# Loads of the retention stage in another order: one output tile a step, the samples' second gates in the third step, the other loads in their order of use

## The chip, the cores and the metric

One core of one Trainium2 chip runs the whole program. The metric is the device time of one execution in microseconds (us); the time before is the median of 3 runs.

## What is computed

The reference is one inference step of a two-layer decoder for a prompt of 1024 tokens and 8 samples of 8 tokens. Layer 0 is stick-breaking attention beside HGRN2, layer 1 is multi-scale retention. The change lies in layer 1, so that is what is shown, cut:

```python
def retention_chunk_scan(q, k, v, log_gamma, s0, chunk):
    ...
    def step(S, inp):
        qc, kc, vc = inp
        o_inter = jnp.einsum('bhtk,bhkv->bhtv', qc, S) * q_decay
        scores = jnp.einsum('bhtk,bhsk->bhts', qc, kc) * intra_decay[None]
        o_intra = jnp.einsum('bhts,bhsv->bhtv', scores, vc)
        S_new = chunk_decay * S + jnp.einsum('bhsk,bhsv->bhkv', kc * k_decay, vc)
        return S_new, o_inter + o_intra

def odd_mixer(h, pos, w_in, w_out, s0, chunk):
    q, k, v, g = jnp.split(h @ w_in, SPLITS_ODD, axis=-1)
    ...
    o, s_new = retention_chunk_scan(q, k, v, log_gamma, s0, chunk)
    o = rms_norm(o).reshape(b, t, W_C) * jax.nn.silu(g.astype(f32))
    return o.astype(h.dtype) @ w_out, s_new
```

There are 4 heads with keys of 256 and values of 512. The prompt is scanned in 8 chunks of 128 tokens; each sample has a state of its own (256x512 for each head) that is read, used and written back. The layer's result is added to its input y1 and is the output.

## The kernel before, in words

The program is written engine by engine: each engine has its own stream of instructions, and semaphores tie them together. Its stages follow one another: projection into layer 0, attention, HGRN2, the output projection of layer 0 merged with the projection into layer 1 (`project_in_now`, tiles named odd_), and last `retention_out` (tiles named rt_), which is retention and its output projection in one loop. The change is in `retention_out`, in the stream of SyncE (SP), which issues nearly all of the stage's loads and stores.

The loop has NSTEP = 32 steps, n = 8 h + c for head h and chunk c. In step n TensorE (PE) does, in this order: the chunk's output o(n) (three products L2333, and four L2442 with the state), the state's increase u(n) (six L2333), the scores and turned keys of step n + 2 (`scores(n + 2)`, L2341 and L2343), the turning of the gated result of step n - 1 (L2354), in each fourth step the outputs of four samples (`sample_outputs`, L2367 and L2371), the increase of one sample's state (`sample_states(n - 1)`, L2387, which for the first eight needs the stacked keys and values), and the output projection of chunk n - 2 (`product_out`, 24 products L2410), whose result VectorE (DVE) adds to the tile y(t) of y1 (`add`, L2629).

Who needs what of SP's loads:

- q(n) and k(n) (L2184, 128 KB each, tile ahead_place): `scores(n)`, so two steps ahead of n. Three buffers each; those of steps 0 to 2 are loaded ahead by `Ahead.load`, and q(n + 3), k(n + 3) are issued at the top of SP's step n.
- v(n) (L2188, 256 KB) and g(n) (L2192, 256 KB, the gate, tile rt_g): ScalarE's `prepare(n)` (L2493) and DVE's `gate` (L2594) of step n. g(n + 3) is issued after SP's wait for the gate of step n.
- s0 (L2196, 512 KB, tile rt_s, four buffers): the sample's state, for `sample_states` on DVE and, all four of a group, for `sample_outputs` in step 2.
- gs (L2201, tile rt_g_s, four issues of 64 KB): the gates of one group of four samples; group 0 is used in step 2 (`gate(unit_of["samples", 0])`), group 1 in step 6.
- raw (L2205, 512 KB): rows of the output weights; two of head 0's four come from `Ahead.load`, the other two from `load_raw(0)`. ScalarE rounds them in step 1 (L2527), DVE and GpSimd take the rest (L2604, L2282, `split_weights`).
- y(t) (L2208, 512 KB for a prompt tile, tiles rt_y and ahead_raw): only `add(0, t)`, two steps after step t.

SP's stream is in program order, so a wait in it holds back all that stands behind. Its waits that matter here: for the split of v (`v_split`), for the gate of the same step (`gated`), and in `store_samples` for DVE's new sample state (`s1_done`).

Beside SP, ScalarE and GpSimd issue small copies from one place of SBUF to another: for each of the first eight steps three of `rt_v_stack` (64 KB each, L2533) and three of `rt_k_stack` (32 KB each, L2288). They are what `sample_states` on PE waits for.

Of the kernel before, what the change touches and what calls it, by code (L numbers as in the profile page):

```python
# [79 lines left out]
def rows_of(t):  # L80
    return P if t < NT - 1 else TS
# [1973 lines left out]
def retention_out(nc, ahead, q_fm, k_fm, v_tm, g_tm, state_in, state_prompt, state_samples, mix_fm, consts, weight, x_of, y_of):  # L2055
# [6 lines left out]
    with nc.cleanup_on_exit(), ExitStack() as ctx:  # L2062
# [3 lines left out]
        NCH, J, R = TP // P, DK // P, DV // P  # L2066
        NGRP, SEQS = 2, NS // 2
# [94 lines left out]
        def qd_until(n):  # L2162

            return n - n // NCH
# [14 lines left out]
        @block.sync  # L2179
        def _(sp):  # L2180
            def load_qk(n):
                h, c = divmod(n, NCH)
                for dst, src in ((q, q_cols), (k, k_cols)):
                    sp.dma_start(dst[:, n % NQ], src[h, :, c]).then_inc(qk_in[n % NQ], 16)  # L2184

            def load_v(n):
                h, c = divmod(n, NCH)
                sp.dma_start(v[:, n % NV], v_rows[c * P:c * P + P, h]).then_inc(v_in[n % NV], 16)  # L2188

            def load_g(n):  # L2190
                h, c = divmod(n, NCH)
                sp.dma_start(g[:, n % NV], g_rows[c * P:c * P + P, h]).then_inc(g_in[n % NV], 16)  # L2192

            def load_s0(n):
                h, c = divmod(n, NCH)
                sp.dma_start(s0[c % SEQS][:], state_in[c, h].rearrange("(j k) v -> k j v", k=P)).then_inc(s0_in[c % SEQS], 16)  # L2196

            def load_gs(h, grp):
                at = TP + grp * ROWS
                for s in range(SEQS):  # L2200
                    sp.dma_start(g_s[s * ROWS:(s + 1) * ROWS, grp, :], g_rows[at:at + ROWS, h]).then_inc(gs_in[grp], 16)  # L2201

            def load_raw(h):
                for r in range(0 if h else 2, R):
                    sp.dma_start(raw_of(h, r), w_rows[:, h * R + r, :]).then_inc(raw_in[r], 16)  # L2205

            def load_y(t):
                sp.dma_start(y[t][0:rows_of(t)], x_of(t)).then_inc(y_in[t], 16)  # L2208

            def store_samples(m):  # L2210
                h, c = divmod(m, NCH)
                sp.wait_ge(s1_done, J * (m + 1))
                sp.dma_start(state_samples[c, h].rearrange("(j k) v -> k j v", k=P), s1[m % 2]).then_inc(s1_left[m % 2], 16)

            load_s0(0)
            load_g(0)
            for x in ahead.left_tm:
                sp.wait_ge(x, LEFT)
            load_raw(0)
            load_g(1)  # L2220
            load_s0(1)
            for n in range(NSTEP):
                h, c = divmod(n, NCH)
                if n + NQ < NSTEP:
                    sp.wait_ge(kt_done, n + 1)
                    sp.wait_ge(qd_done, qd_until(n))
                    load_qk(n + NQ)
                if n + NV < NSTEP:
                    sp.wait_ge(v_split, n + 1)
                    load_v(n + NV)  # L2230
                    if n == 0:
                        load_g(2)
                        load_s0(2)
                        load_s0(3)
                        load_y(0)
                        load_gs(0, 0)
                        load_y(1)
                        load_gs(0, 1)
                    sp.wait_ge(gated, unit_of["step", n] + 1)
                    load_g(n + NV)  # L2240
                if c == NCH - 1:
                    sp.wait_ge(state_done, J * (n + 1))
                    sp.dma_start(state_prompt[h].rearrange("(j k) v -> k j v", k=P), state[:]).then_inc(state_left, 16)
                if n:
                    store_samples(n - 1)
                    if (n - 1) % SEQS and n + 3 < NSTEP:
                        sp.wait_ge(o_done, unit_of["samples", (n - 1) // SEQS] + 1)
                        for x in (n + 2, n + 3) if (n - 1) % SEQS == 1 else (n + 3,):
                            load_s0(x)
                if n < NCH - 3:  # L2250
                    if n == 1:
                        sp.wait_ge(w_split_d, R // 2)
                        sp.wait_ge(w_split_p, R // 2)
                    load_y(n + 2)
                if n == NCH - 1:
                    for seq in range(NS):
                        sp.wait_ge(stacked[seq], NSTACK)
                        sp.wait_ge(stacked_k[seq], NSTACK)
                    load_y(NT - 1)
                    load_y(NT - 2)  # L2260
                if n % SEQS == 3 and h + 1 < HC:
                    sp.wait_ge(gated, unit_of["samples", n // SEQS] + 1)
                    load_gs(h + 1, n // SEQS % NGRP)
                if c == NCH - 1 and h + 1 < HC:
                    sp.wait_ge(w_split_d, R // 2 * (h + 1))
                    sp.wait_ge(w_split_p, R // 2 * (h + 1))
                    load_raw(h + 1)
            store_samples(NSTEP - 1)
            for h, t in outs[-NT:]:
                sp.wait_ge(added, 2 * out_of[h, t] + 2)  # L2270
                sp.dma_start(y_of(t), y[t][0:rows_of(t)]).then_inc(y_left, 16)
            sp.wait_ge(state_left, 16 * HC)
            for i in range(2):
                sp.wait_ge(s1_left[i], 16 * NSTEP // 2)
            sp.wait_ge(y_left, 16 * NT)
# [203 lines left out]
        def _(act):  # L2479
# [30 lines left out]
            def round_mix(m):  # L2510
                kind, n = units[m]
                if kind == "step" and n >= 2:
                    act.wait_ge(full, 2 * out_of[(n - 2) // NCH, (n - 2) % NCH] + 2)
                elif kind == "samples" and n >= NGRP:
                    act.wait_ge(full, 2 * out_of[n // NGRP - 1, NT - 1] + 2)
                hi, _, src = parts_of(m)
                act.wait_ge(tr_done, m + 1)
                nc.scalar.copy(hi, src).then_inc(m_rounded, 1)
# [298 lines left out]
```

## Time and profile before

| | |
|---|---|
| median of 3 runs | 2087.53 us (2085.12 to 2088.31) |
| the profiled execution | 2085.59 us |
| its span in the trace | 2083.8 us |
| PE busy in the span | 1893.4 us (91%) |
| DVE, ScalarE, GpSimd busy | 860.5, 522.4 and 596.6 us |
| HBM read and written | 176.10 MB and 81.40 MB |
| mean granted TensorE clock | 0.949 of full speed |
| `retention_out` on PE | from 1652.33 us to the end |

Times in the trace are us from the span's start. PE's time is a chain of stages; the retention stage takes the last 431 us of it. A row that names DMA shows what a load or store moved and how long it took from its issue to its landing; SPq is the queue of instructions of SyncE. The granted clock is a share of full speed: 1.00 is 2.4 GHz and 0.50 is 1.2 GHz.

### The profile page before, as it was taken

Reading aid. Unit: us, or ns where it says so; the run is one execution under the profiler, and the core shown is the slowest. Engines: PE = TensorE matmul, PEld = TensorE weight load, DVE = VectorE, ACT = ScalarE, POOL = GpSimd, SP = SyncE. Lnnn points to the kernel's source line nnn. Section 1 sums busy time; section 2 is a strip of 40 time slices with the busy share of each in tenths; the row PEclk is TensorE's granted clock in tenths of the full one; section 3 lists DMA queues with packets and bytes.
Section 4 is the critical chain, followed back from the end, with each engine's and each line's share of the span. In section 5 each row is a group of like instructions: output and inputs, shape, how many; then the busy total and the mean of one; then the engine's idle time right before and its main releaser. Section 6 shows DMA issues by size and latency. Waiting matters only on the chain. (4 is left out here: it accounts for less than half of the span.)

```text
span 2083.8 us, 31335 instructions
## 1 busy us (share of the span) xinstructions
PE 1893.4 (91%) x11538; PEld 1518.7 (73%) x11538; DVE 860.5 (41%) x1480; ACT 522.4 (25%) x1133; POOL 596.6 (29%) x532
## 2 busy tenths in 40 slices
PE   6999999967787787596999999999999879999998
PEld 5788998944454454474889998888888747777776
DVE  4551000047787445783444442111000245656564
ACT  5210110145665433242420000000111223323231
POOL 3332222025565201513043222222331142212130
PEclk9999999978988898698999999999999979999999
DMA  4233232152243264615533323222224377665643
GB/s 150 88 104 109 90 110 91 48 166 73 70 120 101 72 195 144 211 65 176 173 115 95 94 84 109 89 86 86 91 93 143 121 196 221 202 191 167 210 137 137
DMA packets 210238, 261.57 MB, mean 126 GB/s; under 512 B 24260, under 2 KB 150916, under 8 KB 209860
## 3 DMA queue, kind: packets, MB, share of 16 engines
q1 hardware_dynamic: 154436, 199.53, 31.1%
q10 hardware_dynamic: 53680, 55.14, 8.1%
q0 software_dynamic: 2000, 5.25, 0.8%
q8 instruction: 80, 1.31, 0.3%
q14 instruction: 42, 0.34, 0.1%
HBM read 176.10 MB, written 81.40 MB: 124 GB/s over the span
## 5 line engine op out<-in xcount | busy, mean ns | idle before, releaser
L440 PE MATMUL odd_bank<-odd_w_hi,odd_h_hi 128*128 128x512 f32 x576 | 224.1, 389 | 0.0
L440 PE MATMUL odd_bank<-odd_w_lo,odd_h_hi 128*128 128x512 f32 x576 | 224.1, 389 | 0.0
L440 PE MATMUL odd_bank<-odd_w_hi,odd_h_lo 128*128 128x512 f32 x512 | 199.2, 389 | 0.0
L388 POOL CAST odd_w_hi<-ahead_raw 128x1024 fp32r<-128x1024 f32 x48 | 51.4, 1071 | 334.5 <-PE odd_bank L440 312.7
L440 PE MATMUL odd_bank<-odd_h_hi,odd_w_hi 128*128 128x362 f32 (+1 forms) x384 | 126.7, 330 | 1.8 <-POOL odd_w_lo L390 1.8
L440 PE MATMUL odd_bank<-odd_h_lo,odd_w_hi 128*128 128x362 f32 (+1 forms) x384 | 126.7, 330 | 0.0
L440 PE MATMUL even_bank<-even_h_hi,even_w_lo 128*128 128x362 f32 (+1 forms) x384 | 126.0, 328 | 0.0
L440 PE MATMUL even_bank<-even_h_hi,even_w_hi 128*128 128x362 f32 (+1 forms) x384 | 125.9, 328 | 0.0
L440 PE MATMUL even_bank<-even_h_lo,even_w_hi 128*128 128x362 f32 (+1 forms) x384 | 125.8, 328 | 0.0
L440 PE MATMUL odd_bank<-odd_h_hi,odd_w_lo 128*128 128x362 f32 (+1 forms) x384 | 125.6, 327 | 0.0
L440 PEld LDWEIGHTS odd_bank<-odd_w_hi,odd_h_hi 128*128 128x128 f32 x576 | 108.1, 188 | 22.5
L440 PEld LDWEIGHTS odd_bank<-odd_w_lo,odd_h_hi 128*128 128x128 f32 x576 | 108.1, 188 | 22.4
L440 PE MATMUL even_bank<-even_w_hi,even_h_hi 128*128 128x512 f32 x288 | 113.6, 395 | 5.9 <-DVE even_head_n L787 4.4
L390 POOL TENSOR_TENSOR odd_w_lo<-ahead_raw,odd_w_hi 128x1024 fp32r<-128x1024 f32 x48 | 115.8, 2414 | 3.8
L440 PE MATMUL even_bank<-even_w_lo,even_h_hi 128*128 128x512 f32 x288 | 112.8, 392 | 0.0
L440 PEld LDWEIGHTS odd_bank<-odd_w_hi,odd_h_lo 128*128 128x128 f32 x512 | 96.1, 188 | 19.9
L1091 POOL CAST ap_k_hi<-first_place 128x512 fp32r<-128x512 f32 (+3 forms) x96 | 48.5, 505 | 197.5 <-DVEq L1232 132.9
L2410 PE MATMUL rt_y<-rt_w_hi,rt_m_hi 128*128 128x512 f32 x256 | 103.3, 403 | 0.0
L440 PE MATMUL even_bank<-even_w_hi,even_h_lo 128*128 128x512 f32 x256 | 100.4, 392 | 0.0
L388 POOL CAST even_w_hi<-even_raw 128x1024 fp32r<-128x1024 f32 x32 | 34.1, 1064 | 231.1 <-PE even_bank L440 192.4
L2410 PE MATMUL rt_y<-rt_w_hi,rt_m_lo 128*128 128x512 f32 x256 | 100.0, 390 | 0.0
L2410 PE MATMUL rt_y<-rt_w_lo,rt_m_hi 128*128 128x512 f32 x256 | 99.7, 390 | 0.0
(333 smaller groups left out, 4083.4 us busy)
## 6 DMA issues: line engine op xcount, KB each, us to landing
ahead_raw<-in_w_in_odd SPq DMA_DIRECT2D x48, 512.0 KB, 3.9
even_raw<-in_w_in_even SPq DMA_DIRECT2D x32, 512.0 KB, 3.8
k_page<-in_cache_k SPq DMA_DIRECT2D x64, 256.0 KB, 3.1
v_page<-in_cache_v SPq DMA_DIRECT2D x64, 256.0 KB, 3.1
rt_s<-in_state_ret SPq DMA_DIRECT2D x32, 512.0 KB, 5.2
v_tm<-odd_shared ACTq DMA_DIRECT2D x64, 128.0 KB, 2.0
g_tm<-odd_shared ACTq DMA_DIRECT2D x64, 128.0 KB, 1.9
ahead_place<-v_tm SPq DMA_DIRECT2D x32, 256.0 KB, 5.2
```

The source lines that it names most:

```text
L388: nc.gpsimd.tensor_copy(hi, r).then_inc(w_hi_done, 1)
L390: nc.gpsimd.tensor_tensor(lo, r, hi.bitcast(F32), ALU.subtract).then_inc(w_split, 1)
L440: mm = pe.matmul(out, stationary, moving, start=(j == 0), stop=(j == len(pairs) - 1))
L1091: nc.gpsimd.tensor_copy(k_hi[:, m, lo:NQ], sums[:, i % NX, lo:NQ]).then_inc(carry_hi, 1)
L2410: mm = pe.matmul(yp[half][:], a[:, r, :], b[:, r, cols], start=(r == 0 and j == 0), stop=(r == R - 1 and j == len(ops) - 1))
```

## The change

It moves loads in SP's stream and changes nothing else. Ahead of the loop, the wait for the stores of the layer before comes first, then g(0), s0(0) and g(1); s0(1) and `load_raw(0)` move into step 0. In step 0, after v(3), come `load_raw(0)`, g(2), s0(1) to s0(3) and the gates of group 0. The tiles y(0), y(1) and the gates of group 1 leave step 0. The tile y(t) is now issued in step t + 1, for t = 0 to 6 (before: y(0) to y(2) in step 0, y(n + 2) in steps 1 to 4), and the gates of group 1 in step 2. The wait for the split weights, which must stand before y(3), moves from step 1 to step 4. No load is added or taken away.

```diff
-            load_s0(0)
-            load_g(0)
             for x in ahead.left_tm:
                 sp.wait_ge(x, LEFT)
-            load_raw(0)
+            load_g(0)
+            load_s0(0)
             load_g(1)
-            load_s0(1)
             for n in range(NSTEP):
                 h, c = divmod(n, NCH)
                 if n + NQ < NSTEP:
                     sp.wait_ge(kt_done, n + 1)
                     sp.wait_ge(qd_done, qd_until(n))
                     load_qk(n + NQ)
                 if n + NV < NSTEP:
                     sp.wait_ge(v_split, n + 1)
                     load_v(n + NV)
                     if n == 0:
+                        load_raw(0)
                         load_g(2)
-                        load_s0(2)
-                        load_s0(3)
-                        load_y(0)
+                        for x in range(1, SEQS):
+                            load_s0(x)
                         load_gs(0, 0)
-                        load_y(1)
-                        load_gs(0, 1)
                     sp.wait_ge(gated, unit_of["step", n] + 1)
                     load_g(n + NV)
...
-                if n < NCH - 3:
-                    if n == 1:
+                if 1 <= n < NCH:
+                    if n == 4:
                         sp.wait_ge(w_split_d, R // 2)
                         sp.wait_ge(w_split_p, R // 2)
-                    load_y(n + 2)
+                    load_y(n - 1)
+                if n == 2:
+                    load_gs(0, 1)
```

The first place is SP's queue from v(3) to k(4), the load that `scores(4)` needs. Names are the tile written and the tensor read; `rt_y<-in_w_out_odd` is the raw weights of head 0, `rt_y<-y` a tile of y1. Before:

```order
L2188 DMA ahead_place<-v_tm 128x512
L2192 DMA rt_g<-g_tm 128x512
L2196 DMA rt_s<-in_state_ret 128x2x512 x2
L2208 DMA rt_y<-y 128x1024
L2201 DMA rt_g_s<-g_tm 32x512 x4
L2208 DMA rt_y<-y 128x1024
L2201 DMA rt_g_s<-g_tm 32x512 x4
L2192 DMA rt_g<-g_tm 128x512
L2208 DMA rt_y<-y 128x1024
L2184 DMA ahead_place<-q_fm 128x256
L2184 DMA ahead_place<-k_fm 128x256
```

With the change:

```order
L2188 DMA ahead_place<-v_tm 128x512
L2205 DMA rt_y<-in_w_out_odd 128x1024 x2
L2192 DMA rt_g<-g_tm 128x512
L2196 DMA rt_s<-in_state_ret 128x2x512 x3
L2201 DMA rt_g_s<-g_tm 32x512 x4
L2192 DMA rt_g<-g_tm 128x512
L2184 DMA ahead_place<-q_fm 128x256
L2184 DMA ahead_place<-k_fm 128x256
```

Three tiles of y1 and one set of sample gates no longer stand ahead of k(4); the raw weights and one sample state now stand behind v(3) and not ahead of q(3).

The second place is SP's queue from the store of the first sample's state (SP's step 1) to the loads at the end of step 2. Before:

```order
L2213 DMA out_ret_sample<-rt_s 128x2x512
L2208 DMA ahead_raw<-y 128x1024
L2184 DMA ahead_place<-q_fm 128x256
L2184 DMA ahead_place<-k_fm 128x256
L2188 DMA ahead_place<-v_tm 128x512
L2192 DMA rt_g<-g_tm 128x512
L2213 DMA out_ret_sample<-ahead_place 128x2x512
L2196 DMA rt_s<-in_state_ret 128x2x512 x2
L2208 DMA ahead_raw<-y 128x1024
```

With the change:

```order
L2213 DMA out_ret_sample<-rt_s 128x2x512
L2208 DMA rt_y<-y 128x1024
L2184 DMA ahead_place<-q_fm 128x256
L2184 DMA ahead_place<-k_fm 128x256
L2188 DMA ahead_place<-v_tm 128x512
L2192 DMA rt_g<-g_tm 128x512
L2213 DMA out_ret_sample<-ahead_place 128x2x512
L2196 DMA rt_s<-in_state_ret 128x2x512 x2
L2208 DMA rt_y<-y 128x1024
L2201 DMA rt_g_s<-g_tm 32x512 x4
```

The y loads stand at the same two places, but they are now y(0) and y(1), used one step after their issue, where before they were y(3) and y(4); the gates of group 1 have come in behind y(1).

## Rows read from the trace of the kernel before

**Rows 1.** The chain of waits, its longest pieces around the stage's start: start, us, what.

```profile
1672.14 18.66 DMA ahead_place<-k_fm
...
1699.03 5.66 PE rt_y L2410 x24
...
1709.59 0.66 PE rt_u L2387 x2
```

**Rows 2.** The timeline of PE: start, us, line, operation, and in brackets the idle time before.

```profile
1667.49 0.60 PE L2354 MATMUL rt_tr<-ahead_place,rt_og 128*128 128x128 f32 x4
1673.93 1.19 PE L2387 MATMUL rt_u<-rt_v_stack,rt_k_stack 24*128 24x512 f32 x2 [5.84 <-issue]
...
1690.85 1.22 PE L2341 MATMUL rt_sckt<-ahead_place 128*128 128x128 f32 x4 [8.99 <-DMA ahead_place<-k_fm]
```

**Rows 3.** Waits of PE from 1700 to the end, the whole answer: waiting and releasing instruction, us, times, longest.

```profile
PE rt_tr L2354 <- DVE rt_ms L2599: 0.2, 1, 0.2
```

**Rows 4.** Timeline of SP, loads and stores in order of their issue.

```profile
1653.14 0.84 SPq L2205 DMA_DIRECT2D rt_y<-in_w_out_odd  x2
...
1659.74 2.08 SPq L2201 DMA_DIRECT2D rt_g_s<-g_tm  x4
...
1662.96 5.02 SPq L2201 DMA_DIRECT2D rt_g_s<-g_tm  x4
...
1672.14 1.45 SPq L2184 DMA_DIRECT2D ahead_place<-k_fm  x1
...
1718.19 0.52 SPq L2208 DMA_DIRECT2D rt_y<-y  x1
```

**Rows 5.** DMA issues in narrow windows (k(4), y(0), y(5), stacked keys early, later): KB each, us to landing.

```profile
ahead_place<-k_fm SPq DMA_DIRECT2D x1, 128.0 KB, 18.7
...
rt_y<-y SPq DMA_DIRECT2D x1, 512.0 KB, 20.8
...
rt_y<-y SPq DMA_DIRECT2D x1, 512.0 KB, 6.2
...
rt_k_stack<-rt_y POOLq DMA_DIRECT2D x3, 32.0 KB, 7.1
...
rt_k_stack<-rt_y POOLq DMA_DIRECT2D x3, 32.0 KB, 4.0
```

**Rows 6.** Busy time by stretch: length, engines' busy us, PEclk, DMA share, GB/s.

```profile
1652.00:1665.00 13.00, 10.22 (x57) 7.88 (x58) 8.33 (x17) 8.58 (x17) 5.46 (x7) 0.87 0.86 297
1668.00:1672.00 4.00, 0.09 (x1) 0.00 (x0) 1.95 (x5) 2.36 (x7) 3.99 (x7) 0.81 1.07 253
1672.00:1676.00 4.00, 2.07 (x4) 1.32 (x5) 2.03 (x4) 2.48 (x4) 2.79 (x5) 0.50 1.07 185
```

**Rows 7.** The same columns: two stretches at the low clock, and work of the same kind later.

```profile
1743.07:1747.67 4.60, 4.60 (x37) 1.79 (x36) 2.54 (x7) 2.18 (x5) 1.28 (x1) 1.00 0.40 99
1690.85:1699.03 8.18, 8.18 (x37) 3.26 (x37) 1.76 (x5) 2.46 (x6) 3.48 (x5) 0.57 0.45 144
1673.93:1681.82 7.89, 7.89 (x15) 4.20 (x15) 7.00 (x6) 5.14 (x9) 6.60 (x4) 0.57 1.08 170
1728.05:1731.85 3.80, 3.80 (x15) 2.45 (x15) 1.35 (x2) 1.19 (x4) 0.74 (x1) 1.00 1.00 306
```

**Rows 8.** Timelines of GpSimd and DVE: stacked keys, a gate, the split of the weights, a state.

```profile
1662.94 1.58 POOL L2288 DMA_DIRECT2D rt_k_stack<-rt_y  x3 [1.86 <-DVE rt_y L2645]
...
1664.28 0.75 DVE L2594 SCALAR_TENSOR_TENSOR rt_og<-rt_o,rt_rs,rt_g 128x512 f32<-128x512 f32 x1 [0.77 <-ACT rt_rs L2508]
...
1677.14 3.37 DVE L2604 TENSOR_TENSOR rt_w_lo<-rt_y,rt_w_hi 128x1024 fp32r<-128x1024 f32 x1
1681.19 1.38 DVE L2657 SCALAR_TENSOR_TENSOR rt_state<-rt_state,rt_u 128x512 f32<-128x512 f32 x2 [0.68 <-PE rt_u L2333]
```

**Rows 9.** Timeline of DVE around the addition of output tile 2: the adds, and the next state.

```profile
1727.00 0.68 DVE L2629 TENSOR_TENSOR rt_y<-rt_y 128x512 f32<-128x512 f32 x1
...
1731.20 1.38 DVE L2657 SCALAR_TENSOR_TENSOR rt_state<-rt_state,rt_u 128x512 f32<-128x512 f32 x2 [2.42 <-PE rt_u L2333]
```

## The prediction

> **What bounds the kernel now.** I read the chain of waits first. From 1699.03 us to the end it runs over PE alone, and the list of PE's waits after 1700 us has a single entry of 0.2 us [rows 1, 3]: there PE is the bound, nothing that the loads do is felt, and work that starts earlier ends earlier by as much. Ahead of it stands one long piece of another kind: 18.66 us for the load of k(4), from its issue at 1672.14 to 1690.8 us [rows 1]. PE's timeline says what that costs: 8.99 us idle before `scores(4)`, and before it 5.84 us idle from 1668.09 (1667.49 + 0.60) to 1673.93, ahead of `sample_states(0)`, which needs the stacked keys and values of sample 0 [rows 2]. "issue" as the releaser only says that the profile shows none; DVE's state was there, so I take the copies into the stack, of which the keys are issued last, at 1662.94 us [rows 8].
>
> Why is k(4) so late? SP's queue holds 3 tiles of y1 (512 KB each) and the gates of group 1 (256 KB) ahead of it, none of them needed before step 2. Their issue was itself held up: four small loads took 5.02 us to issue where the four of group 0 had taken 2.08 [rows 4]; SP waited for room, so k(4) was not only behind in the queues but also issued late. The stretches show the DMA engines full (share about 1) and the rate falling from 297 GB/s to 253 and 185 while it lasts [rows 6]. y(0) took 20.8 us to land, where a tile of the same size took 6.2 us later on [rows 5].
>
> The third cost is the clock. PE idles from 1668.09 us, and the granted clock reads 0.81 in 1668 to 1672 and 0.50 behind [rows 6]; after the second idle time it is low again. The stretch 1673.93 to 1681.82 took 7.89 us; the same work later takes 0.66 + 3.80 = 4.46 us (0.66 for the two L2387 [rows 1], 3.80 for o and u [rows 7]). The stretch 1690.85 to 1699.03 took 8.18 us; the same work in step 6 takes 4.60 us [rows 7].
>
> **The change, part by part.**
>
> *Three y tiles and one set of gates out of step 0.* Counted from the stage's first issue up to and with k(4), SP asked for 6912 KB before: 4 s0, 4 g, 2 raw and 3 y tiles, q, k and v of step 3, 8 small gates, q and k of step 4. Now it is 1536 + 256 KB less, 5120 KB or 5.24 MB. To that I add 0.2 MB of tables and half of three steps' stacks, 0.4 MB: 5.9 MB. At the 297 GB/s of 1652 to 1665 [rows 6] this is 20 us, so k(4) lands near 1672; at 253 GB/s, the rate one stretch later, it is 23 us, near 1675. It can be issued as soon as `gated` of step 0 lets SP go on, that is when DVE's row of 1664.28 us ends, 1665.0 [rows 8], and no longer 1672.14. I take 1674.
>
> *Does PE then wait for it?* `scores(4)` comes 4.5 us of work (at full clock) behind `sample_states(0)`. If that starts at T, k(4) is wanted at T + 4.5 or later.
>
> *T, the stack of sample 0.* Bounds: no wait at all, 1668.1; no gain, 1673.9. The nearest rows: its key copies took 7.1 us in the median of three, and 4.0 us for the ones of 1712.76 us, when the queues are short [rows 5]. In the changed kernel the queues are full till about 1668 and then drain, so I take a value between, T = 1670.5.
>
> *The clock.* It fell by 2 to 3 us into the idle time before, and 1668.1 to 1670.5 is about as long; so I count the fall, with the loss of the first low stretch: 7.89 - 4.46 = 3.4 us. Bounds are 0 and 3.4 + 3.6 = 7.0.
>
> *The sum.* Work from T to the first L2410: 0.66 + 3.80 + 4.60 = 9.1 us, and 3.4 for the clock: 1670.5 + 12.5 = 1683.0, and 0.5 for waits of under a microsecond, 1683.5. Before it was 1699.03. **The gain is 15.5 us.** By terms: 9.0 for k(4), 3.4 of the 5.84 for the stack, 3.6 for the clock in the second low stretch, less 0.5.
>
> *What is late next.* A floor lies near: `sample_states(1)` needs DVE's state of step 2, and that stands on DVE behind the split of the weights, whose last piece ended at 1680.51 us [rows 8]. With 1.38 for the state and 0.66 for the products it allows the first L2410 at 1682.5, or up to 2 us earlier if ScalarE issues its own copies faster. That caps the gain at 16.5 to 18.5 us, whatever T is.
>
> *raw, s0 and g in another order.* The raw weights are issued near 1657 and no longer at 1653.14 us [rows 4], behind 1.5 MB and not behind 0.75; they land near 1665, and ScalarE reads them at 1675. s0(1) to s0(3) are issued before 1660, wanted near 1678. g(0) is issued after the same stores as raw(0) was, by 1653 at the latest, wanted at 1664. The wait for these stores now stands ahead of s0(0), too; it had passed by 1653.1, since raw(0) stood behind it, and costs at most 1 us, in cover. Nothing for all of these; without cover each would cost its own lateness, a few us at most.
>
> *y(t) one step after t.* y(0) is issued after the first sample's store, near 1677, on short queues: 6.2 us as in the later row makes 1683, wanted by DVE near 1688. For the others the row of 1718.19 us is the same place in step 3, where y(2) will be issued: it landed at 1724.4, and DVE adds y(2) at 1727.00 [rows 4, 5, 9], 8.8 us after the issue. Even an add that is late holds nobody at first: DVE idles 2.42 us before its next state [rows 9]. So nothing, with about 5 us of cover. In step 7, y(6) stands ahead of y(8) and y(7), with 3 to 4 us of cover.
>
> *Gates of group 1* are issued in step 2 and wanted in step 6: nothing.
>
> The profiled execution took 2085.6 us, so the sum gives 2070.1. The median of the three runs shown is 1.9 above that execution; I give the time against it: **2072.0 us**.
>
> **The rivals.**
>
> *B, the stack is no earlier and the clock falls as before.* The copies of ScalarE and GpSimd go through queues of their own. If the DMA engines serve the queues in turn, a shorter SP queue does not bring them forward as long as it isn't empty, and it isn't till 1668. Then T stays at 1673.9, the low stretch stays, and the gain is 9.0 us for k(4), plus 3.6 if the clock then holds: 2078.5 to 2074.9. For it: the stack's copies slow down with the rate, not with their place [rows 5, 6]. Against: with y out of the way the engines have drained by the time they land. The Trainium skill, "DMA: Bandwidth & Descriptors", section on queues, rings and completion order, says that each DMA engine goes round robin between the rows of queues that it has work for, a packet at a time. By this rule the sum would be B's 2074.9; the 7.1 against 4.0 us of the key copies show that they do slow down beside a full SP queue, and can't show by what depth.
>
> *C, k(4) still binds.* The rate fell to 185 GB/s beside the same stacks. If they, and not the y tiles, are the cause, then of the 5.9 MB about 2.0 are left at 1665 (13 us at 297 GB/s have moved 3.9), which is 11 us at 185 GB/s; and with its old 18.7 us from an issue at 1666 k(4) lands at 1685. So it lands between 1676 and 1685, and at the late end the gain is 1690.8 - 1685 = 6 us, 2081.5, a little over the bound of what can be measured.
>
> *D, slower.* The tiles y(t) become late: DVE's `add` stands in program order ahead of the next state, and PE's next chunk needs both. That decides from a landing of 8.8 + 2.4 = 11.2 us after the issue. In each of the eight steps of head 0 every us beyond costs one; at the 20.8 us that y(0) took before [rows 5] it is 9.6 x 8 = 77 us less the 15.5, some 2149 us. To come out slower by 4 us it takes 13.6 us a tile. Against it: 6.2 us in the very place, on queues that the change leaves alone there.
>
> *E, more than the sum.* T near 1668 and a clock that holds: the cap, 18.5 us, 2069.0.
>
> **How the numbers follow.** Forecast 0.58 (its own range 2069 to 2074.5), B 0.27, C 0.08, D 0.03, E 0.04. Time: the forecast's, 2072.0. The range from 2066.5 (the cap, from the lowest run, 2085.1) to 2078.0 takes in E, the forecast and most of B. About 0.2%, or 4 us, is what a measurement of this kernel can tell from no change. Faster by over 0.2%: forecast, B, E and half of C, 0.93; within 0.2%: the rest of C, 0.04; slower: D, 0.03.
>
> **What would show it.** In the profile after: k(4) issued by 1667 and landed by 1676; no idle time of PE over 2 us at `scores(4)`; the idle time before the first L2387 at 2 to 3 us (at 5.8 it is B); the first L2410 between 1682 and 1685; one low stretch of the clock and not two; y tiles landing in 5 to 8 us and no wait of PE after 1700. A long load at the head of the chain again would be C. Wrong outright: a first L2410 after 1690, or waits of DVE for y in every step.

## The result, and the profile after

| | before | changed |
|---|---|---|
| median (20 runs each) | 2085.64 us (2081.68 to 2093.60) | 2079.59 us (2069.37 to 2086.78) |
| ratio | | 0.9967, 95% interval 0.9953 to 0.9981 |
| the profiled execution, its span | 2085.59, 2083.8 us | 2084.83, 2083.0 us |
| start of `retention_out` on PE | 1652.33 us | 1654.17 us |
| from there to the end | 431.5 us | 428.8 us |

The kernel is faster, by 6 of the 15.5 us that were forecast. The time is just above the upper end of the range, 2078.0. The profiled execution is one of the slower ones and shows a gain of 2.7 us in the stage; three more profiles of the same kernel, among the experiments, show what the faster ones do.

From here on, moments in the stage are given from its start on PE, with a plus sign, since the start itself lies anywhere from 1649 to 1660 us from one profile to the next. k(4) landed at +38.5 us before, and the forecast's moments were +18.2 for T, +21.7 for k(4) and +31.2 for the first L2410. The changed source is two lines shorter, so L2410 is now L2408, L2341 is L2339, L2387 is L2385.

The chain of waits of the changed kernel still has the load of k(4) as its longest piece, and it took as long as before [rows 1], though 1792 KB less stood ahead of it:

```profile
1666.11 0.76 DVE rt_og L2592
1666.89 0.35 SPq L2192
...
1667.35 1.32 SPq L2184
1668.67 0.04 issue
1668.71 18.51 DMA ahead_place<-k_fm
```

The issue came at +14.5 and no longer at +19.8, right behind the gate, as forecast; the landing is at +33.0 and not at +21.7. PE's timeline shows the two idle times [rows 2]:

```profile
1676.74 1.19 PE L2385 MATMUL rt_u<-rt_v_stack,rt_k_stack 24*128 24x512 f32 x2 [6.80 <-issue]
1687.27 1.01 PE L2339 MATMUL rt_sckt<-ahead_place 128*128 128x128 f32 x3 [2.77 <-DMA ahead_place<-k_fm]
```

The second shrank from 8.99 to 2.77 us. The first did not shrink, it grew from 5.84 to 6.80: the stack of sample 0 came at +22.6, before at +21.6. The stretches (columns as in [rows 6]) show the rate at +6 to +9 us (first row) and the clock afterwards:

```profile
1660.17:1663.17 3.00, 0.97 (x5) 0.45 (x3) 3.00 (x6) 1.93 (x6) 1.41 (x1) 1.00 0.86 215
1676.00:1680.00 4.00, 3.26 (x6) 1.99 (x7) 3.08 (x4) 4.00 (x5) 2.31 (x3) 0.50 0.81 161
1687.27:1700.30 13.03, 13.03 (x46) 6.54 (x47) 3.61 (x7) 3.05 (x8) 3.47 (x5) 0.50 0.48 135
```

The last row is the size of the clock's part. The 2.77 us of idle time were followed by 13 us of work at 0.50, 1.2 GHz, 6.5 us more than it takes at full speed. The kernel before had a low stretch as long (granted clock 0.51 from 1683.90 to 1697.50 us), but half of it lay in the 8.99 us of idle time, and it cost 3.6 us of work [rows 7]. So of the 6.2 us that the wait gave back, the clock took 2.9 and the longer first idle time 1.0; the stage gained 2.7.

The moved tiles y(t) did what was forecast. DMA issues of the changed kernel, y(0), y(1), y(2):

```profile
rt_y<-y SPq DMA_DIRECT2D x1, 512.0 KB, 11.4
...
rt_y<-y SPq DMA_DIRECT2D x1, 512.0 KB, 6.2
...
rt_y<-y SPq DMA_DIRECT2D x1, 512.0 KB, 6.1
```

DVE's first add waits for PE's products and not for a tile, and the waits of PE after 1700 us are one short entry, as before [rows 3]:

```profile
1703.92 0.69 DVE L2627 TENSOR_TENSOR rt_y<-rt_y 128x512 f32<-128x512 f32 x1 [1.97 <-PE rt_y L2408]
```

### The profile page after: what moved, and what is told of

It is laid out like the page before. It is cut to its first block and busy times, and to the rows that moved or that the text cites. A ratio compares the mean times of both kernels' runs of the same rounds, so it can differ in the third digit from the quotient of the medians.

```text
span 2083.0 us, 31335 instructions
## 1 busy us (share of the span) xinstructions
PE 1900.6 (91%) x11538; PEld 1523.8 (73%) x11538; DVE 864.3 (41%) x1480; ACT 522.2 (25%) x1133; POOL 594.7 (29%) x532
## 5 line engine op out<-in xcount | busy, mean ns | idle before, releaser
L2408 PE MATMUL rt_y<-rt_w_hi,rt_m_hi 128*128 128x512 f32 x256 | 104.2, 407 | 0.0
L2408 PE MATMUL rt_y<-rt_w_hi,rt_m_lo 128*128 128x512 f32 x256 | 100.7, 393 | 0.0
L2408 PE MATMUL rt_y<-rt_w_lo,rt_m_hi 128*128 128x512 f32 x256 | 100.5, 393 | 0.0
```

The lines of the kernel that those rows point to most:

```text
L2408: mm = pe.matmul(yp[half][:], a[:, r, :], b[:, r, cols], start=(r == 0 and j == 0), stop=(r == R - 1 and j == len(ops) - 1))
```

## The experiments

One profile each, of one of the kernel's 3 to 20 runs, so that a stage shown need not be the typical one; all moments in us from the stage's start. T is the first `sample_states` on PE. In no kernel is work left out; `twice`, `keep_busy` and `all_a` do some that nobody reads. The ratio is to runs of the kernel before on the same chip.

| kernel | ratio (95%) | T | k(4) lands | first L2410 | stage |
|---|---|---|---|---|---|
| before | 1 | 21.6 | 38.5 | 46.7 | 431.5 |
| changed | 0.9967 (0.9953 to 0.9981) | 22.6 | 33.0 | 42.1 | 428.8 |
| after_again | 0.9945 (0.9924 to 0.9965) | 21.6 | 33.1 | 42.2 | 428.9 |
| after_third | 0.9960 (0.9942 to 0.9977) | 22.3 | 32.1 | 37.0 | 422.3 |
| after_fourth | 0.9933 (0.9912 to 0.9955) | 22.6 | 31.3 | 36.2 | 421.1 |
| y_gs_only | 0.9932 (0.9913 to 0.9951) | 22.5 | 29.4 | 34.3 | 419.2 |
| y_gs_again | 0.9958 (0.9928 to 0.9988) | 24.0 | 30.2 | 35.6 | 420.5 |
| order_only | 1.0001 (0.9986 to 1.0015) | 23.3 | 38.3 | 46.6 | 431.4 |
| raw_first | 0.9959 (0.9943 to 0.9974) | 23.0 | 32.3 | 37.1 | 421.9 |
| k4_early | 0.9927 (0.9907 to 0.9948) | 22.0 | 10.6 | 34.6 | 419.5 |
| k4_ygs | 0.9941 (0.9920 to 0.9963) | 22.6 | 14.2 | 34.6 | 419.5 |
| twice | 0.9994 (0.9981 to 1.0007) | 23.9 | 28.2 | 45.8 | 430.7 |
| head0_first | 0.9976 (0.9964 to 0.9988) | 18.2 | 21.3 | 33.3 | 426.0 |
| late_sp | 0.9945 (0.9927 to 0.9962) | 18.2 | 21.9 | 29.1 | 417.4 |
| late_sp_before | 0.9976 (0.9961 to 0.9992) | 17.5 | 27.6 | 35.7 | 430.6 |
| late_inside | 0.9932 (0.9917 to 0.9947) | 18.1 | 21.6 | 28.9 | 417.2 |
| keep_busy | 0.9950 (0.9934 to 0.9966) | 21.9 | 31.0 | 35.8 | 420.6 |
| all_a | 0.9941 (0.9922 to 0.9960) | 21.2 | 20.8 | 33.6 | 427.4 |

### One part of the change alone

**y_gs_only** moves the tiles y(t) and the gates of group 1, and leaves the first loads in their old order:

```diff
                     if n == 0:
                         load_g(2)
                         load_s0(2)
                         load_s0(3)
-                        load_y(0)
                         load_gs(0, 0)
-                        load_y(1)
-                        load_gs(0, 1)
...
```

> The kernel before with only the y tiles and the gates of group 1 moved; raw, s0 and g ahead of the loop stand as before. Theory L (the engines that serve the 8-row copies into the stacks lag, and a load lands when its last engine has done its share): k(4) still takes 16 to 20 us from issue to landing, PE still idles 5 to 7 us before the first sample_states, and the time is that of the changed kernel, about 6 us below before (0.995 to 0.999). Theory B (the bytes in SP's queue ahead of k(4) set its landing): the raw weights and s0(1) are ahead of v(3) again but the sum of bytes is the same, so the same time, too; this run tells what the order of the first loads is worth, which both put at 0 to 2 us.

**order_only** does the other half; y and gates stay as before:

```diff
-            load_s0(0)
-            load_g(0)
             for x in ahead.left_tm:
                 sp.wait_ge(x, LEFT)
-            load_raw(0)
+            load_g(0)
+            load_s0(0)
             load_g(1)
-            load_s0(1)
...
                     if n == 0:
+                        load_raw(0)
                         load_g(2)
-                        load_s0(2)
-                        load_s0(3)
+                        for x in range(1, SEQS):
+                            load_s0(x)
                         load_y(0)
```

> The kernel before with only the first loads in the new order: g(0), s0(0), g(1) first, raw and s0(1) behind v(3); y(0) to y(2) and both sets of gates stay in step 0. If the new order costs something (theory R: v(3) and the stacks now meet more traffic of SP in the time when they count), it is slower than before by 2 to 6 us (ratio 1.001 to 1.003) and y_gs_only's lead over the changed kernel is explained by it. If it is worth nothing (theory N), the ratio is 0.998 to 1.001 and the lead is chance.

The order alone is worth nothing: stage 431.4 us, ratio 1.0001. The y tiles and gates alone give all of the change's gain. The first profile of `y_gs_only`, 419.2 us against 428.8, looked as if the new order cost 9 us once y is gone. That reading did not stand; see the repeats below.

**raw_first** is the changed kernel with one line moved back:

```diff
+            load_raw(0)
             load_g(1)
             for n in range(NSTEP):
...
                     if n == 0:
-                        load_raw(0)
                         load_g(2)
```

> The changed kernel with the two raw weights loads ahead of the loop again (behind s0(0)), so that 1 MB more is asked for before SP stands at v_split. Theory R (the new order leaves the DMA engines short of work 6 to 9 us into the stage, 215 and 243 GB/s in the two profiles of the changed kernel against 374 and 379 with the old order): that dip goes, k(4) lands 30 us after the stage's start and not 33.1, PE idles less than 1.5 us there, the stage takes 419 to 422 us and not 428.9. Theory N (place of raw is worth nothing): 428 to 430 us, k(4) at 33.

k(4) landed at +32.3, within the 31.3 to 33.1 of the changed kernel's own profiles. The place of the raw weights is thus not shown to matter. The stage, 421.9 us, is as in the changed kernel's two shorter profiles.

### What k(4) and the stack wait for

**k4_early** issues q(4) and k(4) in step 0 behind v(3), ahead of everything that made them late:

```diff
-                if n + NQ < NSTEP:
+                if n + NQ < NSTEP and n != 1:
...
                     if n == 0:
+                        sp.wait_ge(kt_done, 2)
+                        sp.wait_ge(qd_done, qd_until(1))
+                        load_qk(1 + NQ)
                         load_raw(0)
```

> The changed kernel with q(4) and k(4) issued in SP's step 0 right behind v(3), ahead of the raw weights and the four sample states. Both theories: k(4) lands by 1668, PE no longer waits for it. Theory L: the wait goes over to v(4), which ScalarE and then v_split need one step later, and the stack wait before the first sample_states stays at 6 to 7 us; the time is 1 to 3 us below the changed kernel. Theory B: with k(4) out of the way nothing else binds before the weights' split: 3 to 6 us below.

k(4) lands at +10.6 and nobody waits for it, and T stays at +22.0 with 6.28 us of idle time before it. This is the price of the stack alone: a first L2410 at +34.6, a stage of 419.5 us. **k4_ygs** does the same on `y_gs_only`:

> y_gs_only with q(4) and k(4) issued in step 0 right behind v(3). k(4) no longer binds (landed by 14 us after the stage's start); what is left is the wait for the stack, 6 to 7 us, and the weights' split on DVE. Stage 417 to 419.5 us, the time 1 to 2 us below y_gs_only. If the time is above it, what was gained at k(4) is lost at v(4) or at the stack.

It gives +34.6 and 419.5 us too: with y out of the way, k(4) earlier than +29.4 brings nothing, since the stack is last.

**head0_first** cuts the copies into the stack. Only the first head's quarter of samples 0 to 3 is copied in place; heads 1 to 3 follow four steps later, on the same engines.

```diff
-            def stack_keys(seq):
+            def stack_keys(seq, late=False):
+                heads, s = (slice(1, HC), rest_k[seq % SEQS]) if late else (slice(0, 1 if seq < SEQS else HC), stacked_k[seq])
-                    pool.dma_start(k_stack[stack_rows(seq, part), grp].bitcast(F32), ks[rows].bitcast(F32)).then_inc(stacked_k[seq], 16)
+                    pool.dma_start(k_stack[stack_rows(seq, part), grp, heads].bitcast(F32), ks[rows, heads].bitcast(F32)).then_inc(s, 16)
...
+                if SEQS <= n + 1 < NS:
+                    stack_keys(n + 1 - SEQS, True)
```

> The changed kernel with the stack copies of samples 0 to 3 cut in two: those of head 0 where they stood (a quarter of the bytes, 16 KB for the values and 8 KB for the keys), those of heads 1 to 3 four steps later. Same bytes of loads by SP. Theory L: the lag goes, k(4) lands within 10 us of its issue, PE's idle time before the first sample_states falls from 6.8 us to 3 to 5 and that before scores(4) to 0, and the time is 6 to 12 us below the changed kernel (ratio to before 0.991 to 0.994). Theory B: SP's queue is unchanged, k(4) takes 15 us or more, and the time is within 2 us of the changed kernel.

With nothing changed in SP's queue ahead of it, k(4) took 7.7 us and no longer 18.5, and T came at +18.2, the forecast's moment. DMA issues of the changed kernel in 1668 to 1670 us:

```profile
ahead_place<-q_fm SPq DMA_DIRECT2D x1, 128.0 KB, 10.0
rt_v_stack<-rt_raw ACTq DMA_DIRECT2D x2, 64.0 KB
ahead_place<-k_fm SPq DMA_DIRECT2D x1, 128.0 KB, 18.5
rt_k_stack<-rt_y POOLq DMA_DIRECT2D x3, 32.0 KB, 8.6
```

The same view of `head0_first`, 1663 to 1672 us:

```profile
ahead_place<-q_fm SPq DMA_DIRECT2D x1, 128.0 KB, 6.6
ahead_place<-k_fm SPq DMA_DIRECT2D x1, 128.0 KB, 7.7
rt_k_stack<-rt_y POOLq DMA_DIRECT2D x8, 8.0 KB, 5.4
rt_v_stack<-rt_raw ACTq DMA_DIRECT2D x6, 16.0 KB
```

What it won it lost elsewhere. It moved GpSimd's work over a large operation of DVE, and PE then waited 3.85 us for DVE's state, and 3.26 us more for DVE at +55. Its ratio, 0.9976, misses the expected 0.991 to 0.994. DVE's timeline and then, of the same kernel, GpSimd's:

```profile
1672.30 1.22 DVE L2615 TENSOR_TENSOR rt_w_lo<-ahead_raw,rt_w_hi 128x1024 fp32r<-128x1024 f32 x1
1673.44 8.76 DVE L2615 TENSOR_TENSOR rt_w_lo<-rt_y,rt_w_hi 128x1024 fp32r<-128x1024 f32 x1
```

```profile
1674.51 2.39 POOL L2284 TENSOR_TENSOR rt_w_lo<-ahead_raw,rt_w_hi 128x1024 fp32r<-128x1024 f32 x1
1676.84 2.37 POOL L2284 TENSOR_TENSOR rt_w_lo<-rt_y,rt_w_hi 128x1024 fp32r<-128x1024 f32 x1
1679.17 0.72 POOL L2299 TENSOR_TENSOR ahead_place<-ahead_place 128x256 f32<-128x256 f32 x1
1679.85 1.25 POOL L2302 TENSOR_TENSOR rt_v_lo<-ahead_place,rt_v_hi 128x512 fp32r<-128x512 f32 x1
```

The second half of the split, the same shape as the first, was held from 1673.44 to 1682.20 us. The four operations of GpSimd cover 1674.51 to 1681.10 of it.

**twice** adds to the early copies: the values of samples 0 to 3 are copied a second time, into the place of the second group that is filled later anyway.

```diff
                     act.dma_start(v_stack[stack_rows(seq, part), grp].bitcast(F32), vs[rows].bitcast(F32)).then_inc(stacked[seq], 16)
+                    if seq < SEQS:
+                        act.dma_start(v_stack[stack_rows(seq, part), 1].bitcast(F32), vs[rows].bitcast(F32)).then_inc(again, 16)
```

> The changed kernel with each value copy into the stack of samples 0 to 3 made twice, the second time into rows that are overwritten later: 0.79 MB more on the same engines. Theory L: k(4) lands 6 to 10 us later and the first sample_states starts 2 to 5 us later; the time is 6 to 14 us above the changed kernel. Theory B: 0.79 MB over all engines at 250 GB/s is 3 us, and ScalarE's additional issues put some 2 us a step on its own chain: 2 to 5 us above.

The gain was gone (0.9994), but not in the way expected. ScalarE issues the copies, so its own work came later, k(4)'s issue with it (+19.2), and DVE's sample state after that (a wait of 7.44 us). k(4) itself then took 9.0 us and landed at +28.2, earlier than in the changed kernel, where 6 to 10 us later was expected. It is not the stronger dose that it was meant to be: up to k(4)'s landing ScalarE had issued 12 value copies and GpSimd 9 key copies, in the changed kernel 9 and 12. The run shows what more copies cost ScalarE's own work; it says nothing for the copies holding k(4), and why k(4) came earlier is open.

**late_sp** leaves the late three quarters to SP, at the end of its steps 3 to 6, so that ScalarE and GpSimd issue less:

```diff
+                if 3 <= n < 3 + SEQS:
...
+                    seq, rest_of = n - 3, slice(1, HC)
+                    rows = slice(seq * LS, seq * LS + LS)
+                    for part, (vs, ks) in enumerate(((vs_hi, ks_hi), (vs_lo, ks_hi), (vs_hi, ks_lo))):
+                        sp.dma_start(v_stack[stack_rows(seq, part), 0, rest_of].bitcast(F32), vs[rows, rest_of].bitcast(F32)).then_inc(rest, 16)
+                        sp.dma_start(k_stack[stack_rows(seq, part), 0, rest_of].bitcast(F32), ks[rows, rest_of].bitcast(F32)).then_inc(rest, 16)
```

> The changed kernel with the stack copies of samples 0 to 3 cut in two, as in head0_first, but with the copies for heads 1 to 3 issued by SP in steps 3 to 6, so that neither ScalarE nor GpSimd has more to issue. Theory L (the engines that serve the 8-row copies lag): k(4) lands 8 us after its issue, PE idles 2 to 3 us before the first sample_states and not at scores(4); the waits that head0_first had later (3.3 us for m_lo, 0.4 for s) are gone, and the time is 10 to 16 us below before (0.9925 to 0.995). Theory B: as head0_first, 0.9976.

T +18.2, k(4) at +21.9 after 8.3 us, no wait of PE for either k(4) or DVE's state, the first L2410 at +29.1 and a stage of 417.4 us: 14 us less than before the change. The runs' ratio, 0.9945, is not clear of the changed kernel's.

**late_sp_before** puts the same cut on the kernel before:

> The kernel before with the same cut copies and no move of the loads. Theory L in its strong form (the y tiles hurt only because their shares queue on the lagging engines): k(4) lands within 13 us of its issue, and the time is 6 to 12 us below before. Theory B (bytes count on their own): 6.9 MB still stand ahead of k(4), it lands 33 us or more after the stage's start, PE idles there 3 us or more, and the time is 2 to 6 us below before.

T moves there as well, from +21.6 to +17.5, with all three y tiles in the queue, while k(4) still lands at +27.6. So the cut alone gives T, and k(4) needs both: the copies cut and y out of the queue. Even k(4)'s issue, which waited till +19.8 before, came at +14.2 here. DMA issues of k(4), first in `late_sp`, then in `late_sp_before`:

```profile
ahead_place<-k_fm SPq DMA_DIRECT2D x1, 128.0 KB, 8.3
...
ahead_place<-k_fm SPq DMA_DIRECT2D x1, 128.0 KB, 13.4
```

Neither of the two theories of this run held alone. The y tiles and gates, 1792 KB, still cost k(4) 5.7 us (+27.6 against +21.9), about what they take at the 297 GB/s of [rows 6]; the copies cost it 11 us, with y in the queue (+38.5 against +27.6) and without (+33.0 against +21.9).

Its early gain was lost later, in a wait of 3.38 us for a k tile near +83 and a low clock from +83.0 to +96.6.

**late_inside** is `y_gs_only` with the same cut, the late copies in the middle of SP's steps:

> y_gs_only with the cut stack copies of late_sp, the late ones issued by SP in the middle of steps 3 to 6, behind v and ahead of the wait for the gate. Theory L: as late_sp at the start (k(4) lands 8 to 10 us after its issue, first L2410 29 to 31 us after the stage's start), and without the 1.5 us wait that late_sp had for k at step 6, since the late copies stand behind q and k of their own step by less: stage 415 to 417 us. If the late copies hurt wherever they stand: a wait of 1 to 4 us for k at step 5 or 6 and 418 to 425 us.

Its k(4) took 7.7 us and landed at +21.6, its T was +18.1, its first L2410 at +28.9, the shortest stage of all, and its six runs lie within 3.7 us (2071.23 to 2074.91). Its ratio, 0.9932 (0.9917 to 0.9947), is clear of the changed kernel's 0.9967, but a later set of runs gave that kernel 0.9933 too, so the times do not show it to be the faster one. PE's timeline:

```profile
1674.04 0.99 PE L2401 MATMUL rt_u<-rt_v_stack,rt_k_stack 24*128 24x512 f32 x2 [2.35 <-DMA rt_v_stack<-rt_raw]
```

The 5.4 us won at the first L2410 against `y_gs_only` are 2.0 at the end: an idle time of 1.17 us and a low clock from +48.9 to +52.3 took most of the rest.

### The clock

**keep_busy** is the changed kernel with 24 and 14 products that nobody reads, in the two places where PE waited:

```diff
+            def keep_busy(n, count):
+                pe.wait_ge(first_ks, HC)
+                pe.wait_ge(scm_split, n + 1)
+                for _ in range(count):
+                    pe.matmul(yp[0][:], scm_hi[:, n % 2], v_hi[:, n % 2], start=True, stop=True)
```

> The changed kernel with products that nobody reads put into PE's two waits: 24 of 128x512 ahead of the first sample_states, 14 ahead of scores(4). It computes the same. If the clock's fall is what the two idle times cost beside themselves, the granted clock stays at full through the stage's start, the work between them takes 4.5 and 4.6 us, the first L2410 comes 34 to 36 us after the stage's start and not 42.2, and the stage takes 420 to 423 us. If the clock falls for another reason, or the products push the work back, it takes 428 us or more.

The clock did not fall after +5.9, and the stage took 420.6 us. That is 8 us under the profiles of the changed kernel with a second low stretch, and 0.5 under the shortest without one: in the changed kernel only the second fall costs anything; the first one (from about +18 or +19 to +26 or +29) lies ahead of a wait for k(4) and is hidden in it. Where nobody waits for k(4), it does cost: in `k4_early` the work from T to the first L2410 took 12.6 us, and 9.1 at full clock.

**all_a** is `late_inside` with the same products:

> Output tiles and sample gates moved, old first loads, stack copies of samples 0 to 3 cut to head 0 with the rest issued by SP in steps 3 to 6, and 24 and 14 products whose result nobody reads in the two places where PE waited. The copies brought the stage to 417.2 us, with low stretches of the clock at 18.2 to 21.6 and 48.9 to 52.3 us. If the clock is what is left, the stage is 415 to 416.5 us and the ratio 0.991 to 0.993. If the products now stand where no wait is any more, they cost what they take, about 24 x 0.22 + 14 x 0.22 = 8 us less the 2.4 us of wait, the stage is 420 us or more and the ratio 0.994 or more.

In this profile they cost more than they gave, as its second branch had it, and by more: the first L2410 is 4.7 us later than in `late_inside`. (The profiled execution was the slowest of six, 2086.3 us where the median is 2075.55; the ratios of the two kernels, 0.9941 and 0.9932, are not apart.) The rest of the 10 us comes from a new idle time in PE's timeline and what followed it, a stretch with columns as in [rows 6]:

```profile
1738.68 0.49 PE L2353 MATMUL rt_sckt<-ahead_place 128*128 128x128 f32 x2 [1.85 <-DMA ahead_place<-k_fm]
```

```profile
1740.13:1750.33 10.20, 10.20 (x35) 4.23 (x28) 3.32 (x6) 2.27 (x7) 0.83 (x1) 0.50 0.65 158
```

An idle time of 1.85 us, far from the stage's start, was followed by a low clock that cost 5.1 us.

### Why runs of one kernel lie 17 us apart

**after_again**, **after_third** and **after_fourth** are the changed kernel again.

> The changed kernel once more, beside the same runs of before as the others here, for a second profile of it. If what is lost lies in the order of the loads, the stage's length from its first PE instruction to the end (428.8 us in the first profile) comes again within 3 us. If it is chance (when the clock falls, which of the engines lags), it comes out anywhere between 418 and 430, as the one profile of y_gs_only had 419.2.

> The changed kernel itself, once more. Both profiles of it so far show the same retention stage, 428.8 and 428.9 us, with k(4) landing 33 us after the stage's start and the clock low from 32.5 us on, while its runs lie between 2069 and 2087 us. Theory 1 (runs fall on either side of the place where k(4) is late enough to let the clock fall): with a time under 2078 us the stage is 419 to 423 us, k(4) lands before 31 us and there is no low stretch behind 30 us; with a time above 2082 it is 428 to 430 us. Theory 2 (the spread comes from the stages ahead): the stage is 428 to 430 us again whatever the time, and what differs is where it starts, 1650 to 1660 us.

> The same kernel and the same two theories as in the run before it: a stage of 419 to 423 us beside a time under 2078 us and a k(4) that lands before 31 us (theory 1), or 428 to 430 us whatever the time, with only the stage's start moved (theory 2).

Theory 1 holds. The stage falls either way: 428.8 and 428.9 us with k(4) at +33.0 and +33.1, 421.1 and 422.3 us with k(4) at +31.3 and +32.1 (the expectation of "before 31" was too early). PE's timeline of `after_fourth`, and two stretches of it with columns as in [rows 6]:

```profile
1674.44 1.19 PE L2385 MATMUL rt_u<-rt_v_stack,rt_k_stack 24*128 24x512 f32 x2 [6.87 <-issue]
...
1683.24 0.71 PE L2339 MATMUL rt_sckt<-ahead_place 128*128 128x128 f32 x4 [1.47 <-DMA ahead_place<-k_fm]
```

```profile
1683.24:1688.04 4.80, 4.80 (x36) 1.99 (x36) 2.82 (x7) 2.39 (x6) 3.51 (x5) 1.00 0.71 233
1688.04:1696.27 8.23, 8.23 (x34) 6.13 (x34) 3.31 (x5) 0.67 (x4) 0.00 (x0) 1.00 0.83 276
```

Here the 13.03 us after `scores(4)` run at 1.00; in the first profile the same length of time ran at 0.50. That is 6.5 of the some 7 us between the two kinds of run. The remaining spread is the stage's start: 1648.8 and 1651.8 us in the two short ones, 1654.2 and 1656.7 in the two long ones. Whether start and kind are tied is open; `y_gs_again` started at 1654.8 and was short. What makes the stages ahead start it earlier or later was not tried.

> The output tiles and sample gates moved, the first loads as before the change, once more. If the order of the first loads decides the stage, it is again 418 to 421 us with k(4) landing near 29 us and a wait under 1.5 us at scores(4). If its 419.2 us was one draw of a stage that can fall either way, it may show 426 to 430 us with a second low stretch of the clock, as the changed kernel did.

The stage came again as short: 420.5 us, k(4) at +30.2, no second fall. With the old first loads k(4) landed at +29.4 and +30.2, with the new ones at +31.3 to +33.1 (four profiles, and +31.0 in `keep_busy`). So beside the y tiles' move the new order makes k(4) 1 to 4 us later in these few profiles, and two of the four reach the edge. The times do not show it: of the kernels that ran together, `after_third` and `after_fourth` have medians of 2078.08 and 2073.67 us and `y_gs_again` 2075.05, and one of its four runs took 2088.11, so the old order may fall over the edge as well. One difference of the two kernels stands early, at +6 to +9 us, in what the DMA engines moved. A stretch with columns as in [rows 6], of `y_gs_only`, to be read against the 215 GB/s of the changed kernel's first stretch above:

```profile
1656.63:1659.63 3.00, 2.50 (x13) 1.76 (x11) 3.00 (x6) 2.19 (x6) 1.28 (x1) 0.99 1.01 374
```

In `raw_first` and `keep_busy` the same stretch moved 309 and 318 GB/s, and k(4) landed at +32.3 and +31.0 all the same. So this dip is not shown to be the cause, and which of the moved loads makes k(4) later is open.

## Why the prediction was right or wrong

- **Direction, and y.** Right. y(t) one step after t holds nobody, and rival D did not come: y(0) took 11.4 us where 6.2 was taken, y(1) to y(5) 4.5 to 7.0.
- **k(4) is issued when the gate lets SP go.** Right in what released it: the gate's row ended at +12.7, as forecast. The issues of g(3) and q(4) stood between and took 1.8 us, so k(4) was issued at +14.5. That the y tiles had to go for it is not so: with the copies cut it was issued at +14.2 behind all of them.
- **"I take 1674" for its landing: the step that failed.** The sum divided the bytes ahead of k(4) by a rate. It measured +33.0, 33.1, 32.1 and 31.3 where +21.7 was forecast; the load took 16.8 to 18.6 us with 5120 KB asked for and 18.7 with 6912 KB. That is rival C's late end, "its old 18.7 us from an issue at 1666". The same sum, run on the kernel before, would have shown it: 7.1 MB and the same 0.6 MB at 297 GB/s are 26 us, and k(4) landed there at +38.5, 12.6 us later; with the change it is 20 us and 11 to 13 us later. In `late_sp` and `late_sp_before`, with a quarter of the early stack copies, the sum comes out within 2 us (+21.9 for 20, +27.6 for 26). So the bytes of the y tiles were sized about right; the term that the sum lacked is what the stack copies cost a load beside them, some 11 us, where all 960 KB of them that were issued up to its landing would take 3.3 us at 297 GB/s. That it is the copies is shown, by one profile of each of these kernels and by `head0_first` and `late_inside` (7.7 us, +21.3 and +21.6). How they do it is argued. These are copies of 8 rows (the 24 stacked rows are three such parts). The Trainium skill, "DMA: Bandwidth & Descriptors", section "Why a DMA increments its semaphore by 16 and not by 1", states that a transfer runs on the largest number of engines up to 16 that divides the slowest dimension of both its sides, and that from SP's and ScalarE's queues these are the lowest-numbered. By this rule 8 of the 16 engines carry all of ScalarE's copies, and a load of 128 rows lands when the slower half has done its part. The trace agrees in part: q(4) and k(4) are equal, were issued 1.36 us apart and count up one semaphore together, by 32. Its first 16 counts came from +20.7 to +23.2 and the other 16 from +25.5 to +33.1, so that the profile tells the two as landed after 10.0 and 18.5 us; in `head0_first` all 32 came from +18.4 to +21.3, and the two took 6.6 and 7.7 us. But in `after_third` 30 of the 32 had come by +26.4 and only the last two at +32, so what is latest can be less than half of the engines. Which engines are slow no row shows.
- **"A value between, T = 1670.5": failed, and it was rival B.** The stack came at +21.6 to +22.6 in four profiles, before at +21.6. `k4_early` and `k4_ygs` say the same with k(4) out of the way. So the 3.4 us for the stack were 0. The copies were held by their own bulk, not by the y tiles: cut to a quarter they arrive at +17.5 even with all of y in the queue. B's price was 9.0 us for the gain, 12.6 with the clock; the two short stages give 9.2 and 10.4 (431.5 less 422.3 and 421.1). That the median's gain is C's price of 6 us is luck: it lies between profiles that gained 2.6 and profiles that gained 9 to 10.
- **The clock.** The fall at the first idle time was forecast with its cost of 3.4 us; it came, but lay hidden in the wait for k(4). The second was forecast to go, for 3.6 us. It went in two profiles of four. In the other two it cost 6.5 us in place of 3.6, as the idle time had shrunk and work stood in its place. The step had k(4) unfelt, and no term for a small wait: PE waited 1.5, 2.4, 2.8 and 4.9 us, and after the last two the clock was low.
- **The order of the first loads, "nothing for all of these".** Right alone (1.0001). Beside the y tiles' move k(4) came 1 to 4 us later with it, in four profiles against two.
- **The floor at DVE's state.** Not reached by the changed kernel. Where T was early, it was in `head0_first` that PE waited there.

Together: of the 15.5 us forecast, 3.4 for the stack were not there, k(4) was still waited for, 1.5 to 4.9 us, and in a part of the runs the second fall took 6.5 more; the medians say 6.

## What to carry to other kernels

Before a sum of bytes over a rate is trusted for a load's landing, run it on the kernel before, where the landing is on the trace; what it misses there (12.6 us here) is the term to look for. Many small copies between places of SBUF with few rows are a candidate, and cutting them for one run shows it. When a wait of the tensor engine is shrunk and not removed, price the clock at the whole low stretch that may follow, in work, and not at what it cost beside the long wait. And profile a kernel more than once when its runs lie further apart than the gain: here the first two profiles showed a stage 7 us longer than the next two.

## What was not expected of the hardware

- An idle time of 1.85 us (`all_a`) and of 2.77 and 4.87 us (the changed kernel) was followed by a low clock, 10.2, 13.0 and 13.0 us of work; one of 1.76 us in `all_a` and one of 2.36 us in `after_third` were not. The length of the idle time alone does not tell.
- An operation of DVE with two inputs took 1.22 us, 3.0 to 3.4 us beside one large operation of GpSimd ([rows 8] and the changed kernel), and 8.76 us beside four in a row. The Trainium skill, "SBUF — State Buffer", section "SBUF: two separate sides", states that the two engines share a pair of ports as an exclusive lock, held for a whole instruction. The trace agrees with a lock. In the kernel before DVE did get a turn between two of GpSimd's: GpSimd's first ended at 1679.43, DVE's at 1680.51, and GpSimd's second took 3.35 us, where it took 2.37 in `head0_first`. The 8.76 us say more: DVE got no turn between four, though its row starts 1.07 us ahead of the first.
- Equal loads from one queue, issued 1.36 us apart and counted by one semaphore, are told as landed after 10.0 and 18.5 us, since the 32 counts came in two groups of 16.
